# The halo part of the pooling products on all 128 rows of the array

### What is the reference?

```python
POOL_WINDOWS = (2, 4, 8, 16)
h = rms_norm(x, norm_g) * (1.0 + scale) + shift
u, ... = split_in(h @ w_in)

def pool_mix(u, w_pool, pool_scale):
    B, L, _ = u.shape
    ug = u.reshape(B, L, POOL_GROUPS, POOL_GROUP_DIM)
    cs = jnp.cumsum(ug.astype(jnp.float32), axis=1)
    cs = jnp.concatenate([jnp.zeros_like(cs[:, :1]), cs], axis=1)
    t = jnp.arange(L)
    pooled = []
    for gi, w in enumerate(POOL_WINDOWS):
        lo = jnp.clip(t - w // 2, 0, L)
        hi = jnp.clip(t + w // 2, 0, L)
        cnt = (hi - lo).astype(jnp.float32)
        csg = cs[:, :, gi]
        pooled.append((csg[:, hi] - csg[:, lo]) / cnt[:, None])
    pooled = jnp.stack(pooled, axis=2).astype(u.dtype)
    d = pooled - ug
    out = jnp.einsum('blgc,gcd->blgd', d, w_pool).reshape(B, L, POOL_WIDTH)
    return out * pool_scale
```

### What was edited?

GpSimd writes zeros into rows 64 to 127 of xhH at the start of the program, and TensorE waits for that before the window groups. The halo product reads all 128 rows of xhH and of win[:, 1]; rows 64 to 127 of win[:, 1] are zeros from the host already.

```diff
+        xh_zero = sem("xh_zero")
...
             nc.gpsimd.memset(ones[:], 1.0).then_inc(ones_rdy, 1)
+            pool.wait_ge(ones_rdy, 1)
+            nc.gpsimd.memset(xhH[HALO_ROWS:P, :].bitcast(F32), 0.0).then_inc(xh_zero, 1)
+            pool.wait_ge(xh_zero, 1)
             low(("shift", 0))
...
                     mm(out, xrH[:, c], win[:, 0, q], start=True, stop=False)
                     mm(out, xrL[:, c], win[:, 0, q], start=False, stop=False)
-                    last = mm(out, xhH[0:HALO_ROWS, c], win[0:HALO_ROWS, 1, q], start=False, stop=True)
+                    last = mm(out, xhH[:, c], win[:, 1, q], start=False, stop=True)
...
             pe.wait_ge(xhL_rdy, 1)
+            pe.wait_ge(xh_zero, 1)
             pe.wait_ge(win_in, 16)
```

### What did one profiled run look like?

The page is one execution under the profiler, slowest core; times in us unless marked ns, Lnnn a source line. Parts: engine busy times, 40 slices in busy tenths (PEclk is TensorE's granted clock), DMA queues, the critical chain, the costliest instruction groups (busy, mean ns, idle before and its releaser), DMA issues.

```text
span 376.5 us, 5031 instructions; the slowest of 8 cores (354.9 to 376.5 us)
## 1 busy us (share of the span) xinstructions
PE 351.3 (93%) x1948; PEld 294.2 (78%) x1948; DVE 233.1 (62%) x336; ACT 200.6 (53%) x274; POOL 162.2 (43%) x121
## 2 busy tenths in 40 slices
PE   6998888999989999999999999999999989899692
PEld 5347776887967798789889889888898978777482
DVE  0146789945997835654643555544707779784965
ACT  3128874825358747264654645547526356647432
POOL 0005749450716346251352353335135099079900
PEclk9899998996999988888888888888888999999988
DMA  6998874970278369655454454641661787764801
GB/s 191 334 326 273 269 239 150 288 259 1 84 252 250 143 227 288 232 161 211 124 163 188 155 177 144 215 162 71 225 215 36 239 266 174 302 223 127 305 17 56
DMA packets 11768, 73.04 MB, mean 194 GB/s; under 512 B 1568, under 2 KB 1696, under 8 KB 3552
## 3 DMA queue, kind: packets, MB, share of 16 engines
q1 hardware_dynamic: 11600, 72.18, 58.7%
q0 software_dynamic: 144, 0.52, 0.4%
HBM read 72.18 MB, written 0.52 MB: 193 GB/s over the span
## 4 chain that ended last, share of the span: by engine, by line
PE 70%; DVE 12%; DMA 5%; ACT 5%; issue 5%; POOL 2%; ACTq 0%; DVEq 0%; POOLq 0%
PE psW L258 8%; PE psW L259 8%; PE psW L260 8%; PE psT L1353 6%; DMA wraw<-in_stream 5%; PE psS L1603 2%; PE psO L260 2%; PE psS L1607 2%; PE psS L1604 2%; PE psO L259 2%; PE psS L1605 2%; PE psO L258 2%; PE psS L1606 2%; PE psW L1429 2%; ACT whi L672 2%
## 5 line engine op out<-in xcount | busy, mean ns | idle before, releaser
L576 POOL TENSOR_TENSOR wlo<-wraw,whi 128x512 fp32r<-128x512 f32 x112 | 154.0, 1408 | 178.2 <-ACT whi L672 178.2
L672 ACT ACTIVATE whi<-wraw 128x2048 fp32r<-128x2048 f32 x45 | 85.7, 1909 | 13.9 <-DMA wraw<-in_stream 13.0
L576 DVE TENSOR_TENSOR wlo<-wraw,whi 128x2048 fp32r<-128x2048 f32 x17 | 40.7, 2401 | 18.8 <-ACT whi L672 18.5
L935 DVE TENSOR_TENSOR ptL<-psT,ptH 128x512 fp32r<-128x512 f32 (+1 forms) x48 | 27.2, 595 | 26.1 <-ACT ptH L672 26.1
L672 ACT ACTIVATE ptH<-psT 128x512 fp32r<-128x512 f32 (+1 forms) x48 | 23.8, 525 | 29.2 <-PE psT L1353 28.9
L258 PE MATMUL psW<-whi,hTH 128*128 128x512 f32 (+1 forms) x88 | 37.9, 430 | 1.5 <-POOL wlo L576 1.1
L1184 DVE TENSOR_REDUCE nmax<-psS 128x1 f32<-128x1280 f32 x16 | 23.9, 1491 | 20.2 <-PE psS L1607 20.2
L260 PE MATMUL psW<-whi,hTL 128*128 128x512 f32 (+1 forms) x88 | 36.3, 412 | 0.0
L259 PE MATMUL psW<-wlo,hTH 128*128 128x512 f32 (+1 forms) x88 | 36.2, 412 | 0.0
L831 ACT ACTIVATE E<-psS,nmax 128x1280 f32<-128x1280 f32 x16 | 21.3, 1330 | 12.5 <-DVE nmax L1184 12.5
L1353 PE MATMUL psT<-ident,E 128*128 128x128 f32 x160 | 25.5, 297 | 1.2 <-DVE ptL L935 1.2
(11 more groups left out here) (250 smaller groups left out, 804.9 us busy)
## 6 DMA issues: line engine op xcount, KB each, us to landing
wraw<-in_stream SPq DMA_DIRECT2D x58, 1024.0 KB, 7.0
wraw<-in_xk SPq DMA_DIRECT2D x5, 1024.0 KB, 13.8
row<-in_rows SPq DMA_DIRECT2D x6, 256.0 KB, 8.4
wv<-in_wv SPq DMA_DIRECT2D x1, 1024.0 KB, 11.6
wkv<-in_wkv SPq DMA_DIRECT2D x1, 768.0 KB, 12.1
win<-in_win POOLq DMA_DIRECT2D x1, 512.0 KB, 5.8
gate<-in_gate_b SPq DMA_DIRECT2D x1, 512.0 KB, 11.7
xo<-in_xk SPq DMA_DIRECT2D x1, 512.0 KB, 8.0
```

The source lines that it names most:

```text
L576: last = engine.tensor_tensor(lo(p)[:, cols], raw(p)[:, cols], hi(p)[:, cols].bitcast(F32), ALU.subtract)
L672: return nc.scalar.activation(out, x, ACT.Copy, scale=scale)
L935: return tt(out, x, h.bitcast(F32), ALU.subtract)
```

### How fast was the old version?

| | before |
|---|---|
| median of 3 runs | 378.49 us (377.93 to 378.92) |
| profiled execution | 378.23 us |
| its span on the slowest core | 376.5 us |
| TensorE busy | 351.3 us (93%) |
| VectorE busy | 233.1 us (62%) |
| ScalarE busy | 200.6 us (53%) |
| GpSimd busy | 162.2 us (43%) |

### What was expected?

The prediction took TensorE to set the pace where the change acts; 3.0 us from the second stretch and 1.8 us from the first made about 4.8 us, giving 373.7 us, range 371.2 to 377.0 us.

### Did it help?

The edit saved 6.2% of the run time.

| | before | after |
|---|---|---|
| median | 378.63 us (10 runs) | 355.15 us (9 runs) |
| lowest and highest | 376.09 and 379.82 us | 354.39 and 373.26 us |
| ratio to before | | 0.9384, 95% interval 0.9357 to 0.9411 |
| TensorE busy, slowest core | 351.3 us | 324.3 us |
| predicted | | 373.7 us (371.2 to 377.0) |

The kernel is 6.2% faster, 23.5 us, where 1.3% was forecast. The profiled execution took 355.38 us. Of the ten executions of the kernel after, two have such a pair as well (at 0.90 to 0.91); they took 370.97 and 373.26 us.

A forecast was written before the change was run, and what follows sets the result against it.

The forecast's parts named there:

- The price of the 64-row product: TensorE window groups: going to 64 rows and back costs 0.38 us a group, 6.1 us over 16 groups.
- What reaches the end: Two stretches of window groups: 3.0 us of the second whole, 1.8 us of the first 3.0, together about 4.8 us.
- The zeroing costs nothing: GpSimd memset of 64 x 1024, starting at about 0.8 us in idle time before 30.0 us: no cost.
- the mean clock of 0.82 from 127 to 300 us: Granted clock over scores and later work, read from the profile before; no gain from it in the 4.8 us.
- the way to the other side: Denser products bring longer low-clock stretches, taking back 4.8 us and 2 more: 380.5 us; chance of slower 0.05.

The follow-up runs named there:

- run 7: Not a label of a run: in "had also run 7 us of that stage" run is a verb, said of the kernel before, at half the clock.

### Why was the prediction right on the products and wrong on the time?

**Main cause of the measured outcome.** The change took the kernel from 378.63 to 355.15 us, and about three quarters of that is a clock that the kernel before lost. On chips where the kernel before takes 378 us, pairs of neighbouring cores run about 160 us of dense attention and projections (the long stretch) at 0.81 of TensorE's clock, which lies between its levels of 1.2 and 2.4 GHz. This happened in all 24 executions of the kernel before there, and with the halo product on all 128 rows in 4 of 16, which took 371 to 375 us. A kernel with 128-row products whose groups were each computed twice, so that it saved no time in them, took 360.69 us on one chip beside 378.61 us of the kernel before and 355.75 us of the changed one: 17.9 us are the clock, 4.9 us the shorter groups.

**The price of the 64-row product: right.** The prediction took 0.38 us a group as the price of going to 64 rows and back, since 256 columns on 128 rows start every 0.12 us elsewhere. After the change three products take 0.36 us in place of 0.74 us. The Trainium skill, TensorEngine Tiling (Array Packing), section Key Properties, says that changing the tiling mode drains TensorE; the trace agrees in that the longer distances around the 64-row product are gone (0.31 us from it back to a 128-row product before, 0.12 us after).

**What reaches the end: right in the sum, the split not settled.** The groups stand in two stretches of eight, at 83 us and at 119 us. The prediction let all 3.0 us of the second through and 1.8 us of the first, 4.8 us in all, since VectorE is busy behind the first. The sum measured 4.9 us between the kernel of doubled groups and the changed one, and 6.8 us on core 7 of the two profiles, which ran at 0.98 to 0.99 of the clock before and after. With the second stretch alone on 128 rows the kernel took 361.10 us against 364.36 us, 3.3 us; with the first alone 361.23 us, 3.1 us, though the ratio of that run leaves room for 0.7 to 3.4 us. By the cores that kept their clock the first stretch gave 3.2 us and the second 2.3 us, so the 1.8 us were probably too few and the 3.0 us too many, and that their sum came out is in part luck. Behind the first stretch VectorE's work did move: on core 2 its next work, the sum of kv and kvb, began at 87.2 us in place of 92.2 us, and TensorE's wait for pooled grew from 1.1 to 2.6 us; but the kernel before had also run 7 us of that stage at half the clock.

**The zeroing costs nothing: right.** It took 0.95 us in idle time at 0.9 us; with it alone the kernel took 363.85 us against 364.36 us, and 377.85 us against 378.94 us on another chip.

**The step that failed.** The prediction read the mean clock of 0.82 from 127 to 300 us and took it as a given of the dense stage, to be had again after the change; its sum put the clock at nothing. The clock was the largest term, 17.9 us of 22.9 us. The prediction then named, as the way to the other side, that denser products would bring longer stretches at a low clock, like the one from 87.4 us on (7 us at half the clock). The runs showed the reverse. The profile before held a hint: cores 6 and 7 did the same dense work and had a mean clock of 0.98 and 0.99, with spans 14 to 22 us shorter than those of the other six. So 0.81 was no fixed property of the stage, and the slowest core's time held about 20 us that a small change could give back or not. The range, 371.2 to 377.0 us, counted in none of that.

**What brings the low clock, as far as the runs go.** A low pair is two neighbouring cores with a mean clock below 0.93. It isn't the zeroing that keeps the clock up: with it alone all 10 executions had a low pair. It isn't the time at which the dense work begins: with doubled 128-row groups it begins about where it did and 2 of 24 pairs were low. Either stretch on 64 rows is enough: 8 of 16 pairs were low with each, against 71 of 96 with both on 64 rows and 4 of 64 with none. So something in the 64-row groups makes the low clock far likelier, but it isn't the only thing: on the chip where the kernel before takes 364 us it had no low pair in 31 executions, while 4 of 31 executions of kernels with 128 rows in one or both stretches had a whole die (four cores) low. The Trainium skill, TensorE: Matmul & The Clock Gate, Part 1, section Seeing it yourself, tells of a peak-current limiter that takes a whole die to 13/16 of the clock once three of its cores run dense matmuls and holds it while the load lasts. The level agrees, 0.812 in the records here. The condition doesn't carry over as it stands: all eight cores run this dense load in every kernel, and core 2 of the changed one had a clock of 1.00 from 131 to 287 us on a chip where the kernel before took 378.61 us. Nor did the level hold while the load lasted: on core 2 of the kernel before it ended at 294 us with TensorE still busy.

**What stays open.** The doubled groups differ from the groups before in two things, the rows and the gaps between the products; no run took them apart, for instance with 128-row products spaced out. Nor is it known what in the chip makes the stretch come, last 162 us and then end in mid-stage, or why on one chip the kernel before had no low pair in 31 executions. The changed kernel was not run on that chip; the two stretches there add up to 6.4 us by the medians and 4.1 us by the ratios, an estimate of 358 to 360 us, 0.982 to 0.989 of before.

### What carries over to other kernels?

A product that uses fewer rows of the array than its neighbours costs time around it, 0.38 us here for one of 256 columns; where the missing rows can be zeroed in an idle place, the full array is the cheaper one. Before predicting from the slowest core of an eight-core kernel, set its granted clock beside that of the cores that do the same work: if one holds 0.81 and another 1.0 over a long dense stage, that is time that a change may set free or bring on, and the range has to hold both cases. Measure a variant that puts the saved time back, and make the comparison on more than one chip, before the gain is ascribed to the work that was removed.

### What did the runs show of the hardware that was not expected?

- A long stretch at 0.812 of the clock: 162 us in the clock records of six cores, starting 131.3 to 131.7 us after each span's start, 5 to 7 us into the dense work. It came in pairs of neighbouring cores (0 to 5 in the profile before), and within a pair both begin and end within 0.3 us. At 0.81 a 128x512 product starts every 0.26 us (core 2), at the full clock every 0.23 us (core 7):

```profile
160.59 0.43 PE L1606 MATMUL psS<-k2H,q2T 128*128 128x512 f32 x1
160.85 0.43 PE L1607 MATMUL psS<-k2L,q2T 128*128 128x512 f32 x1
...
149.11 0.39 PE L259 MATMUL psW<-wlo,hTH 128*128 128x512 f32 x1
149.34 0.39 PE L260 MATMUL psW<-whi,hTL 128*128 128x512 f32 x1
```

- The chip decides too. The kernel before took 364.36 us on one chip (31 runs, no low pair) and 378.61 and 378.94 us on others (24 runs, each with a low pair). On the first chip 0.81 came in short pieces of 3 to 15 us, again at the same times on both cores of a pair. Core 2 of the kernel with doubled groups had a mean of 0.97 from 127 to 290 us there:

```profile
127.00:290.00 163.00, 160.50 (x922) 141.01 (x921) 96.74 (x113) 95.17 (x112) 75.06 (x59) 0.97 0.61 200
```

- The 64-row groups of the first stretch also go with the lower level of 1.2 GHz. In the five profiles of kernels that have them, 20 of 40 cores fell to half the clock between 86 and 92 us, for 3.4 to 6.8 us, while TensorE was busy without a gap; in the six profiles of kernels with 128 rows there, none of 48 did (13 of those fell at 103 to 109 us instead, one of the other 40). On core 2 of the kernel before it began at 87.2 us and ran past the last group:

```profile
88.00:94.00 6.00, 6.00 (x24) 5.10 (x24) 3.50 (x7) 3.47 (x5) 0.78 (x1) 0.50 0.00 0
```

  It isn't the cause of the long stretch: cores 0, 3 and 5 of that profile had the long one without it, and core 6 had it without the long one.
